# Nine slots instead of ten in the ring of expert rows, and the whole zq weight block kept for a layer's second tile

## What was changed

The ring of expert rows has nine slots in place of ten (with it the diagonal matrices). The space of one slot, 8 KB in each partition, goes to the kept block, which is now the whole of `zq`: the layer's first tile loads it into a place of its own, the second tile loads nothing of it. In stage 0 there are two places in `uv_rows` in place of three, so four places rotate besides the kept one.

```diff
-ROWS = AHEAD * B
+ROWS = 9
...
-FIRST_PLACES = [2, 3, 4, 0, 1] * 3 + [2, 0, 1, 0, 1]
+KEPT = "zq"
+KEPT_PLACE = 4
+FIRST_PLACES = [KEPT_PLACE] + [2, 3, 0, 1] * 3 + [2, 3, 0, 1, 0, 1, 0]
...
-        zq_kept = sb("zq_kept", [P, KC * BLK // 2])
+        kept = sb("kept", [P, KC * BLK])
...
-            blocks = [b for job in jobs for b in JOB_BLOCKS.get(job, ())]
+            kept_earlier = dense is not None and not own_half
+            blocks = [b for job in jobs for b in JOB_BLOCKS.get(job, ()) if not (kept_earlier and b == KEPT)]
...
-            places = FIRST_PLACES if first else [i % RING for i in range(len(blocks))]
+            in_ring = [b for b in blocks if b != KEPT]
+            places = FIRST_PLACES if first else [KEPT_PLACE if b == KEPT else in_ring.index(b) % RING for b in blocks]
...
+                if name == KEPT:
+                    return kept[:, :]
...
                     elif loads_smalls:
-                        load_kept()
                         load_smalls(0, N_SMALL).then_inc(sems["smalls_loaded"], 16)
...
-                        "zq": query_rows,
+                        "zq": lambda: rows_product("ZQ", need_weights("zq"), h_t),
```

More of the change, by code:

```diff
@@ L437, in load_smalls @@
                             "a p n -> (a p) n"))
-                    def load_kept():
-                        sp.dma_start(zq_kept[:, :], block_of("zq", 0, 2 * D)).then_inc(sems["zq_half_loaded"], 16)
                     def load_block(name):
[L443 to L447, removed]
                         sp.dma_start(place_rows(name), block_of(name)).then_inc(w_landed[place[name]], 16)
@@ L454, in _ @@
                         load_smalls(0, n_first).then_inc(sems["mix_gain_loaded"], 16)
-                        load_kept()
-                        load_block("zq")
+                        sp.dma_start(place_rows("zq")[:, 0:2 * D], block_of("zq", 0, 2 * D)).then_inc(
+                            sems["zq_half_loaded"], 16)
+                        sp.dma_start(place_rows("zq")[:, 2 * D:4 * D], block_of("zq", 2 * D, 2 * D)).then_inc(
+                            w_landed[place["zq"]], 16)
                         sp.dma_start(fixed[:, :], a["fixed"]).then_inc(sems["fixed_loaded"], 16)
@@ L1311, in need_weights @@
                     def need_weights(name):
-                        pe.wait_ge(w_landed[place[name]], 16 * use[name])
+                        if name in place:
+                            pe.wait_ge(w_landed[place[name]], 16 * use[name])
                         return weights(name)
@@ L1332, in turn_normed, with first_rows @@
                             turn(job, [src[:, (4 * i + c) * P:(4 * i + c + 1) * P] for c in range(4)])
-                    def query_rows():
-                        out, later = open_job("ZQ"), weights("zq")
-                        kept = zq_kept[:, :].rearrange("p (c n) -> p c n", c=KC // 2)
+                    def first_rows():
+                        out, w = open_job("ZQ"), weights("zq")
                         for c in range(KC):
                             if c % 4 == 0:
-                                if c:
+                                if c == 0:
+                                    pe.wait_ge(sems["zq_half_loaded"], 16)
+                                else:
                                     need_weights("zq")
[L1342 to L1347, removed]
+                                wait_drained(pe, f"NT{c // 4}")
+                            mm = pe.matmul(out[:, :], h_t[:, c, :], w[:, c, :], start=(c == 0), stop=(c == KC - 1))
                         close_job(mm, "ZQ")
@@ L1643, in _ @@
                     if first:
+                        steps["zq"] = first_rows
                         steps["pq0"] = lambda: cols_product("PQ0", need_weights("pq0"), range(0, 2))
```

## The program it belongs to

```python
def _peer(h, wq, sub_keys, u, v):
    ...
    gate = jax.nn.softmax(top_s, axis=-1).astype(h.dtype)
    n_chunks = T // TOKEN_CHUNK

    def chunk(args):
        hc, ic, gc = args
        act = jax.nn.gelu(jnp.einsum('cd,chkd->chk', hc, u[ic]))
        return jnp.einsum('chk,chkd->cd', gc * act, v[ic])
...
def reference(x, mem, positions, norm_mix_g, w_in, cmp_pe, cmp_w1, cmp_w2, conv_w, conv_b, conv_ln_g, conv_ln_b,
              conv_pw_w, conv_pw_b, pool_w, pool_scale, w_out, norm_xa_g, norm_mem_g, xa_wq, xa_wkv, xa_wo,
              norm_ffn_g, peer_wq, peer_subkeys, peer_u, peer_v, final_g):
    B, S = x.shape[0], x.shape[1]
    for l in range(DEPTH):
        h = _rmsnorm(x, norm_mix_g[l])
        z = h @ w_in[l]
        (zq, zkc, zvc, zks, zvs, zkw, zvw, zg, za, zb, zp) = jnp.split(z, IN_OFFSETS, axis=-1)
        ...
        x = x + jnp.concatenate([o_nsa, o_conv, o_pool], axis=-1) @ w_out[l]
        x = x + _cross_attention(_rmsnorm(x, norm_xa_g[l]), _rmsnorm(mem, norm_mem_g[l]), xa_wq[l], xa_wkv[l], xa_wo[l])
        x = x + _peer(_rmsnorm(x, norm_ffn_g[l]), peer_wq[l], peer_subkeys[l], peer_u[l], peer_v[l])
    return _rmsnorm(x, final_g)
```

## Baseline

| | before |
|---|---|
| median of 3 runs | 1783.05 us (1780.39 to 1783.82) |
| the profiled execution | 1776.44 us, span 1774.6 us |
| VectorE busy | 1101.5 us (62%) |
| TensorE busy | 1347.9 us (76%) |
| GpSimd busy | 666.6 us (38%) |
| moved by DMA | 696.57 MB, mean 393 GB/s |
| of this by gathers | 536.90 MB |
| first gather issued at | 201.1 us |
| first loads of stages 1, 2, 3 and 4 issued at | 221.5, 641.0, 1043.2, 1446.0 us |

### Profiler output for the unedited kernel

One profiled execution on the slowest core, in us unless ns is written; L12 is line 12 of the kernel. 1 busy time (PEld: TensorE's weight loads), 2 busy tenths in 40 slices (PEclk: granted clock), 3 DMA queues, 4 the chain that ended last, 5 costly groups with the idle time before them and its releaser, 6 DMA issues. The chain is left out here.

```text
span 1774.6 us, 22728 instructions
## 1 busy us (share of the span) xinstructions
PE 1347.9 (76%) x8310; PEld 688.1 (39%) x8310; DVE 1101.5 (62%) x2760; ACT 515.6 (29%) x1295; POOL 666.6 (38%) x1028
## 2 busy tenths in 40 slices
PE   7999886579999867677778776767878765655555
PEld 4856842235564533222364433223354431111111
DVE  5510488984343758798444757798544768964444
ACT  3421232263212222226222222225332222221112
POOL 0000224344333424345333434344433445565551
PEclk9999987789999979878989988787999887687778
DMA  9642699999999999999999999999999999999996
GB/s 393 278 165 81 274 425 419 417 405 422 421 423 421 422 420 422 421 405 420 423 422 420 422 420 423 414 380 421 423 422 421 422 419 419 417 419 421 422 421 273
DMA packets 87232, 696.57 MB, mean 393 GB/s; under 512 B 10064, under 2 KB 10192, under 8 KB 11728
## 3 DMA queue, kind: packets, MB, share of 16 engines
q0 software_dynamic: 73728, 536.90, 72.9%
q1 hardware_dynamic: 13392, 158.21, 21.7%
HBM read 692.97 MB, written 2.10 MB: 392 GB/s over the span
## 5 line engine op out<-in xcount | busy, mean ns | idle before, releaser
L503 POOL DMA_INDIRECT uv_rows<-uv_in,idx x512 | 505.5, 987 | 1065.8 <-PE acc_pe L1296 822.4
L1296 PE MATMUL acc_pe<-uv_rows,diag 64*64 64x512 f32 x4096 | 621.6, 736 | 326.7 <-ACT diag L1024 312.2
L544 DVE CUSTOM_DVE_ANT_0 uv_rows<-uv_rows,h_ps 128x1024 f32<-128x1024 f32 x512 | 608.8, 1218 | 250.8 <-DMA uv_rows<-uv_in,idx 239.1
L1296 PEld LDWEIGHTS acc_pe<-uv_rows,diag 64*64 64x64 f32 x4096 | 155.5, 155 | 701.7 <-ACT diag L1024 488.0
L1017 ACT ACTIVATE gelu_b<-act_b,h_scale 128x2 f32<-128x2 f32 x255 | 75.1, 294 | 766.6 <-DVE act_b L544 761.6
L1323 PEld LDWEIGHTS bank<-h_t,w_ring 128*128 128x128 f32 x1600 | 180.5, 192 | 20.7 <-issue 16.7
L1323 PE MATMUL bank<-h_t,w_ring 128*128 128x128 f32 x1600 | 185.0, 276 | 2.7 <-DMA w_ring<-blocks_in 1.7
L497 POOL TENSOR_TENSOR diag<-ident_st,gate 128x64 f32<-128x64 f32 x512 | 160.9, 315 | 9.6
L1323 PE MATMUL bank<-w_ring,h_t 128*128 128x512 f32 x352 | 160.1, 609 | 5.6 <-ACTq L1065 5.6
L1024 ACT ACTIVATE diag<-diag,gelu_b 128x64 f32<-128x64 f32 x510 | 149.6, 340 | 8.3
L1062 ACT ACTIVATE area<-bank 128x512 f32<-128x512 f32 (+2 forms) x77 | 43.2, 561 | 231.8 <-PE bank L1323 168.7
(11 more groups left out here) (213 smaller groups left out, 1205.0 us busy)
## 6 DMA issues: line engine op xcount, KB each, us to landing
w_ring<-blocks_in SPq DMA_DIRECT2D x59, 2048.0 KB, 11.9
uv_rows<-blocks_in SPq DMA_DIRECT2D x9, 2048.0 KB, 14.5
uv_rows<-uv_in,idx POOLq DMA_INDIRECT x512, 17.6
w_ring<-blocks_in SPq DMA_DIRECT2D x3, 1024.0 KB
zq_kept<-blocks_in SPq DMA_DIRECT2D x2, 1024.0 KB, 8.2
tcon<-tile_consts_in SPq DMA_DIRECT2D x4, 432.5 KB, 12.5
xs<-x_in SPq DMA_DIRECT2D x2, 512.0 KB, 16.8
uv_rows<-blocks_in SPq DMA_DIRECT2D x1, 1024.0 KB, 9.4
```

The lines of the kernel that those rows point to most:

```text
L503: nc.gpsimd.indirect_dma_start(uv_rows[:, slot_of(k, earlier), :, :].rearrange("p a n -> p (a n)"), None, a["uv"], bass.IndirectOffsetOnAx ...
L544: v.tensor_tensor_reduce(u_row, u_row, h_ps[:, :], 1.0, 0.0, ALU.mult, ALU.add, act_b[:, k // B % AHEAD, k % B:k % B + 1]).then_inc(sems[" ...
L1296: mm = pe.matmul(acc_pe[c * HT:(c + 1) * HT, r * BLK:(r + 1) * BLK], diag[tok, slot_of(k), :], uv_rows[tok, slot_of(k), 1, c * BLK:(c + 1) ...
```

## Forecast, written ahead of the run

The prediction took the DMA engines as the bound from about 201 us; slot costs of 2.5, 2.5, 2.5 and 1 to 2.5 us, less 2.5 us saved in the third tile, gave about +6 us: 1788.5 us, range 1778 to 1797.

## Timing with the edit

New time over old: 1.0097, so slower.

The changed kernel took 1800.93 us (median of 4 runs, 1792.70 to 1810.53) against 1782.69 us before, which is the median with a fourth run beside the three in the table above. The ratio is 1.0097, with a 95% interval of 1.0069 to 1.0125, so +17.3 us with an interval of +12.3 to +22.3. Run a second time as it is, with more runs on each side, it took 1795.41 us against 1783.39 us: 1.0061 (1.0044 to 1.0077), or +10.9 us. The change makes the kernel slower, by some 11 to 17 us.

A forecast was written before the change was run, and what follows sets the result against it.

The forecast's parts named there:

- The kernel is bound by its DMA engines: From the first gathers near 201 us, DMA engines at a share of about 1.0 and 420 GB/s set the time.
- a gathered row is worth 2.49 us: In the gathers, a row of 1.05 MB takes 2.49 us of DMA time at 421 GB/s.
- The saved megabytes: At the start of each layer's second tile, a zq half-block load goes away: at most 5.0 us, stage 1's megabyte lost.
- The missing slot: After stretches where landed rows fill the ring: 2.5 us in each of stages 1 to 3, 1 to 2.5 in the last.
- The sum: Over the four tiles with experts, slot costs less the counted saving: about +6 us, to 1788.5 us.
- Nine slots are plenty in the steady state: In steady gathering, a row lands 17.6 us after issue, so seven slots are in flight and nine suffice.
- Stage 0 stays as it is: In stage 0, loads run ahead of TensorE even with one place fewer, so no time is added.

## Afterwards

### Why the prediction had the direction right and the size wrong

The main cause of the slower time is the missing slot. With the ring cut to nine slots and nothing else changed, the kernel took 1.0072 of the time before (1.0052 to 1.0092), +12.8 us; with eight, +48.5 us. With ten slots and only the second tile's loads of `zq` left out (its first half is used twice) it took 0.9990 (0.9974 to 1.0006), -1.8 us. The two sum to +11.0 us; the whole change was measured at +17.3 us (interval 12.3 to 22.3) in 4 runs and at +10.9 us in 8 more, beside the same runs of before as the two parts.

- *The kernel is bound by its DMA engines, and a gathered row is worth 2.49 us.* Right. The rate is about 421 GB/s wherever the ring is not full, and no 15 us stretch of the eight traces is above 433 GB/s, so that an idle stretch is not made up for later. The DMA time lost (the time by which the engines fell short of 421 GB/s) is the time added: against the mean of two traces of before, 16.8 us for 18.2 us of span with nine slots, and 47.8 for 47.6 with eight. The Trainium skill, DMA: Bandwidth & Descriptors, in Specifications, gives 435 GB/s as the ceiling of the ports into SBUF. The 421 GB/s of these traces lies 3% under it.
- *The saved megabytes give at most 5.0 us, and net about 2.5, as the one saved in stage 1 is lost where VectorE is full.* Borne out: -1.8 us, with an interval of -4.6 to +1.1. From 240 to 255 us the four traces without that load had 233 to 294 GB/s, and the four with it 351 to 419; between 210 and 300 us this lost 4.5 us of DMA time on average, more than the 2.5 us of the megabyte. Stage 3 is the one that became shorter, by 4.5 us against the mean of two traces of before, in one trace.
- *The missing slot costs 8.5 to 10 us: one row in each of stages 1 to 3, and 1 to 2.5 us in the last.* This term of the sum failed. With nine slots and nothing else changed it measured 12.8 us (9.3 to 16.4), and its trace has two rows in each of the three stages: 428.4, 408.1 and 406.2 us against means of 423.0, 403.0 and 401.1 us in two traces of before, which differ among themselves by 3.3 to 5.3 us in a stage. The size of a single idle stretch was about right (2.2 and 2.0 us in the two stretches named next); their number was not. The term was sized by the stretches in which the trace of before already showed idle DMA engines, with VectorE busy for 12.2 to 14.4 of 15 us. With nine slots other stretches ran dry as well, which ten had only just carried. In the cross-attention of stages 2 and 3 the rate fell to 358 and 365 GB/s, from 425 in the first trace of before and 406 and 412 in the second, with TensorE busy for 12.83 of 15 us and VectorE for 5.34. TensorE holds slots as well as VectorE, since the experts' products that free them stand in order behind its dense work. That is about 4 of the 16.8 us; about 3.6 us lie between 300 and 420 us, where the second trace of before has idle stretches and the first has few, and about 5 us around the starts of stages 3 and 4, where the holder of the slots was not looked into.
- *The sum is about +6 us, to 1788.5 us.* Its own terms give 6.0 to 7.5 us, so it took the low end. The first measurement, 1800.93 us, lies above the stated range of 1778 to 1797 us, and the second, 1795.41 us, inside it.
- *Nine slots are plenty in the steady state.* Right where no engine holds the slots for long: with nine slots nothing was lost from 420 to 630, from 810 to 930 and from 1575 to 1700 us. It says little of the time, which is lost in the stretches between.
- *Stage 0 stays as it is with one place fewer.* Its first gather was issued at 198.9 and 199.8 us after, at 201.1 and 199.5 us before, so nothing was lost up to there. The places were not changed alone; the two parts that were sum to the whole within intervals of some 3 us each.
- *Unseen in the prediction:* in stage 2 of the changed kernel TensorE waited 7.2 us for the whole block `zq`, where before it could begin with the first half. From 630 to 720 us this lost about 2 us of DMA time more than in the kernels that load the halves apart. Loading them apart took that wait away and brought 1.5 us, which is within the noise of the comparison.

The larger of the two measurements of the whole change lies 6 us over the sum of its parts, though the interval of that sum, an estimate of 6 to 16 us from those of its parts, overlaps the 12.3 to 22.3 us measured. More runs on both sides brought it to the sum; what made the first four runs longer, up to 1810.5 us, no trace shows, as the profiled one was the fastest of them.

### What to carry to other kernels

The depth of a ring in front of a saturated queue is not priced by the stretches that are idle now alone, but also by those that would be if one slot went: look at every hold-up of each engine that frees slots, in order of its own work, and compare its length with what is in flight at its start. The price is steep: here the tenth slot is worth 12.8 us and the ninth 35.7 us, while the 2.1 MB that one slot's space saved is worth about 2. And the megabyte saved in stage 1, where the ring is full and the engines run dry anyway, gave nothing back. Take more than one trace of before when the sum is under 1%: two traces of the same kernel differed by 10.8 us of lost DMA time.

### What the runs showed of the hardware

Stage 1 begins at 221.5 to 230.0 us in the eight traces, though the first gather was issued between 198.9 and 202.8 us. Two traces of the kernel before, the same program, differ by 4.2 us in it. In the last 20 us of stage 0, while the first gathers run, TensorE's matmuls come singly in some executions, with up to 1.15 us of idle time between them that the trace puts down to nothing but issue. The second trace of the kernel before:

```profile
208.81 0.28 PE L1323 MATMUL bank<-h_t,w_ring 128*128 128x128 f32 x1
209.62 0.36 PE L1323 MATMUL bank<-h_t,w_ring 128*128 128x128 f32 x1 [0.54 <-issue]
210.33 0.27 PE L1323 MATMUL bank<-h_t,w_ring 128*128 128x128 f32 x1 [0.35 <-issue]
211.75 0.36 PE L1323 MATMUL bank<-h_t,w_ring 128*128 128x128 f32 x1 [1.15 <-issue]
212.46 0.27 PE L1323 MATMUL bank<-h_t,w_ring 128*128 128x128 f32 x1 [0.35 <-issue]
213.87 8.09 PE L1323 MATMUL bank<-h_t,w_ring 128*128 128x128 f32 x59 [1.14 <-issue]
```

In the first trace of before the same 64 matmuls took 7.31 us in one piece; here they take from 208.81 to 221.96 us. ScalarE is held up at the same time: it takes up a bank at 214.04 us that TensorE had filled by 209 us. In the first trace of the changed kernel such gaps last until 211.86 us, and the mean granted clock was 0.60 from 210 to 215 us, that is, mostly at 1.2 GHz, the lower of TensorE's two levels; from 211.86 us on 62 matmuls took 9.90 us. What stops both engines was not isolated. Of the eight traces only the first of before has no such gaps, and its second trace has them too, so they are not a cost of the change.
